# Moving the preparation of an RWKV segment into the doubling levels of the segment before it, on double-buffered tiles

**Profile.** How to read it: one execution, slowest core, us unless ns; L and a number is a source line. 1 busy time by engine, 2 the same in 40 slices (tenths; PEclk the granted TensorE clock), 3 DMA queues, 4 the chain that set the end, 5 groups by cost and what they waited for, 6 DMA issues and landing times.

```text
span 11172.5 us, 123519 instructions; the slowest of 8 cores (11084.8 to 11172.5 us)
## 1 busy us (share of the span) xinstructions
PE 5589.8 (50%) x29320; PEld 3443.3 (31%) x29320; DVE 3837.7 (34%) x8394; ACT 3662.0 (33%) x7844; POOL 1522.9 (14%) x3038
## 2 busy tenths in 40 slices
PE   2445544447445544457545444453764545544438
PEld 1134433413134433413200433442221024443323
DVE  1433333432433333331311333344232123333342
ACT  1144444322144444321112444443211134444421
POOL 0011111121011111121110111111111001111121
PEclk9666666668666666667755666666776556666669
DMA  7100000013100000013100000000221000000003
GB/s 137 25 1 1 1 2 1 2 29 58 25 1 1 1 1 1 1 31 74 31 0 1 1 1 1 1 1 1 49 37 19 0 1 1 1 1 1 1 16 70
DMA packets 38309, 175.44 MB, mean 16 GB/s; under 512 B 12016, under 2 KB 16880, under 8 KB 22640
## 3 DMA queue, kind: packets, MB, share of 16 engines
q0 software_dynamic: 22176, 143.21, 7.2%
q1 hardware_dynamic: 15440, 24.33, 0.7%
HBM read 296.56 MB, written 14.16 MB: 28 GB/s over the span
## 4 chain that ended last, share of the span: by engine, by line
PE 45%; DVE 17%; ACT 15%; issue 14%; DMA 4%; POOL 3%; DVEq 1%; ACTq 0%; POOLq 0%; SPq 0%
PE pb L146 40%; ACT t L166 7%; ACT L166 5%; DVE t L169 5%; DVE t L188 5%; POOL t L169 3%; PE pt L155 2%; PE pb L148 2%; ACT t L184 2%; DVE t L177 2%; DMA stg<-wmod 1%; DVE t L174 1%; PE pb L155 1%; DVE t L173 1%; DVE xT L177 1%
## 5 line engine op out<-in xcount | busy, mean ns | idle before, releaser
L146 PE MATMUL pb<-t 128*128 128x128 f32 (+1 forms) x12672 | 2139.8, 329 | 1.0 <-DVE t L169 0.5
L146 PEld LDWEIGHTS pb<-t 128*128 128x128 f32 x12672 | 1881.7, 202 | 174.2 <-issue 39.2
L184 ACT COPY t<-pb 128x256 f32<-128x256 f32 (+3 forms) x2576 | 932.0, 362 | 2618.9 <-DVE t L169 1158.4
L169 DVE TENSOR_TENSOR t<-pb,t 128x256 f32<-128x256 f32 (+1 forms) x2432 | 1048.2, 432 | 1426.9 <-PE pb L146 703.9
L146 PE MATMUL pb<-hT,stg 128*128 128x512 bf16 x4992 | 1257.6, 416 | 343.3 <-DMA stg<-win 190.7
L146 PE MATMUL pb<-t,onesbd 128*128 128x128 bf16 (+1 forms) x432 | 121.3, 281 | 2554.0 <-DVE t L177 1310.6
L146 PE MATMUL pb<-t,t 128*128 128x128 bf16 (+2 forms) x4656 | 890.3, 324 | 718.7 <-DVE t L169 432.1
L166 ACT ACT_TABLE_LOAD x791 | 1014.9, 1283 | 363.3 <-PE pb L146 114.9
L166 ACT ACTIVATE t<-pb 128x512 bf16<-128x512 f32 (+3 forms) x1008 | 506.3, 503 | 1869.7 <-PE pb L146 1801.4
L169 POOL TENSOR_TENSOR t<-zc,t 128x128 bf16<-128x128 bf16 x192 | 82.2, 428 | 5971.6 <-ACT t L166 5971.6
L188 DVE RECIPROCAL t<-t 128x128 f32<-128x128 f32 (+4 forms) x384 | 571.7, 1489 | 936.4 <-ACT t L166 848.5
(11 more groups left out here) (104 smaller groups left out, 4511.8 us busy)
## 6 DMA issues: line engine op xcount, KB each, us to landing
stg<-wgu POOLq DMA_DIRECT2D x44, 1024.0 KB, 7.8
stg<-win POOLq DMA_DIRECT2D x36, 1024.0 KB, 7.7
stg<-wmod POOLq DMA_DIRECT2D x24, 1024.0 KB, 10.8
stg<-wdn POOLq DMA_DIRECT2D x32, 704.0 KB, 6.0
stg<-wout POOLq DMA_DIRECT2D x8, 1024.0 KB, 11.6
xT<-xp SPq DMA_DIRECT2D x1, 4096.0 KB, 14.8
yp<-xT SPq DMA_DIRECT2D x1, 4096.0 KB, 12.3
xT<-xs SPq DMA_DIRECT2D x1, 4096.0 KB, 14.4
```

Of the source, the lines that this page charges most:

```text
L146: o = self.op("pe", lambda e: e.matmul(out, lhsT=lhsT, rhs=rhs, start=start, stop=stop), r, w, extra)
L169: return self.op(eng, lambda e: e.tensor_tensor(out=out, in0=in0, in1=in1, op=op), r, w)
L184: return self.op("act", lambda e: e.copy(out=out, in_=in_), r, w)
```

**Old kernel.**

| what | value |
|---|---|
| time, median of 2 runs | 11110.72 us (11095.84 to 11125.6) |
| profiled execution, its own time | 11173.54 us |
| its span | 11172.5 us |
| PE busy | 5589.8 us (50%) |
| PEld busy | 3443.3 us (31%) |
| DVE busy | 3837.7 us (34%) |
| ACT busy | 3662.0 us (33%) |
| of it table loads | 1014.9 us, 791 of 1283 ns |
| POOL busy | 1522.9 us (14%) |
| mean granted TensorE clock, slowest core | 0.663 |

**Computes.**

```python
def wkv_step(S, inp):
    r, w, k, v, a, b = inp
    sa = jnp.einsum('bhvk,bhk->bhv', S, a)
    S = S * w[:, :, None, :] + sa[..., None] * b[:, :, None, :] + v[..., None] * k[:, :, None, :]
    y = jnp.einsum('bhvk,bhk->bhv', S, r)
    return S, y

def rwkv_mix(r, k, v, xw, xa, xg, P, l, init_state):
    ...
    kk = heads(k * P['c_k_k'][l].astype(f32))
    kk = kk * lax.rsqrt(jnp.sum(kk * kk, axis=-1, keepdims=True) + 1e-12)
    ...
    for d in range(2):
        wlog = -jax.nn.softplus(-(P['c_w0'][l, d].astype(f32) + tw @ P['c_w_up'][l, d].astype(f32))) - 0.5
        decay = jnp.exp(-jnp.exp(wlog))
        a = jax.nn.sigmoid(P['c_a0'][l, d].astype(f32) + xa @ P['c_a_up'][l, d].astype(f32))
        kt = heads(k * (1.0 + (a - 1.0) * P['c_k_a'][l].astype(f32)))
        ah = heads(a)
        xs = tuple(jnp.moveaxis(t, 1, 0) for t in (rh, heads(decay), kt, vh, -kk, kk * ah))
        S_fin, y = lax.scan(wkv_step, init_state[:, d].astype(f32), xs, reverse=(d == 1))
        y_sum = y_sum + jnp.moveaxis(y, 0, 1)
        bonus = bonus + jnp.sum(rh * kt * r_k, axis=-1, keepdims=True) * vh
```

**Modification.** The preparation of the next segment is emitted between levels.

The preparation becomes a function of its own, `prep_piece`, for one pair of heads. AT, BT, KT, RT, RK and eL get a second buffer, and the segments of a layer, of both directions and all lanes, form one list. The pieces of the first segment are emitted before the loop; the three pieces of each later segment are emitted after the levels 0, 2 and 4 of the segment before it. All four matmuls of a piece now write PSUM bank 6, where before they wrote banks 4, 5, 6 and 4. The arithmetic is the same.

```diff
-        AT = [A([128, NSEG], BF16) for _ in range(3)]
-        BT = [A([128, NSEG], BF16) for _ in range(3)]
-        KT = [A([128, NSEG], BF16) for _ in range(3)]
-        RT = [A([128, NSEG], BF16) for _ in range(3)]
-        RK = [A([128, NSEG], BF16) for _ in range(3)]
-        eL = [A([128, NSEG], F32) for _ in range(3)]
+        AT = [[A([128, NSEG], BF16) for _ in range(3)] for _ in range(2)]
+        BT = [[A([128, NSEG], BF16) for _ in range(3)] for _ in range(2)]
+        KT = [[A([128, NSEG], BF16) for _ in range(3)] for _ in range(2)]
+        RT = [[A([128, NSEG], BF16) for _ in range(3)] for _ in range(2)]
+        RK = [[A([128, NSEG], BF16) for _ in range(3)] for _ in range(2)]
+        eL = [[A([128, NSEG], F32) for _ in range(3)] for _ in range(2)]
...
-        def seg(d, sgi, tagS):
+        def prep_piece(d, sgi, ps, pr):
             cols = slice(sgi * NSEG, (sgi + 1) * NSEG)
-            for pr in range(3):
+            if True:
                 tqn = ["tq%d" % i for i in range(8)]
                 kb.ts("dve", tq[0][:], CK[pr][:, cols], pv[:, b + 100 + pr:b + 101 + pr], None, ALU.mult,
                       r=zctok(3 + pr) + ["pv"], w=[tqn[0]])
                 kb.actf(t1b[:], tq[0][:], AF.Square, r=[tqn[0]], w=["t1b"])
-                kb.mm(PB[4][:, 0:NSEG], lhsT=onesbd[:], rhs=t1b[:], r=["t1b", "onesbd"], w=["pb4"])
-                kb.actf(tq[2][:], PB[4][:, 0:NSEG], AF.Sqrt, bias=1e-12, scale=1.0, r=["pb4"], w=[tqn[2]])
+                kb.mm(PB[6][:, 0:NSEG], lhsT=onesbd[:], rhs=t1b[:], r=["t1b", "onesbd"], w=["pb6"])
+                kb.actf(tq[2][:], PB[6][:, 0:NSEG], AF.Sqrt, bias=1e-12, scale=1.0, r=["pb6"], w=[tqn[2]])
                 kb.recip(tq[2][:], tq[2][:], r=[tqn[2]], w=[tqn[2]])
                 kb.tt("dve", tq[0][:], tq[0][:], tq[2][:], ALU.mult, r=[tqn[0], tqn[2]], w=[tqn[0]])
-                kb.mm(PB[5][:, 0:NSEG], lhsT=wlr[0:64, l, d, pr * 128:(pr + 1) * 128], rhs=CWA[0:64, cols],
-                      r=["wlr"] + zctok(9), w=["pb5"])
-                kb.actf(tq[3][:], PB[5][:, 0:NSEG], AF.Sigmoid, bias=pv[:, b + 88 + 3 * d + pr:b + 89 + 3 * d + pr],
-                        scale=1.0, r=["pb5", "pv"], w=[tqn[3]])
+                kb.mm(PB[6][:, 0:NSEG], lhsT=wlr[0:64, l, d, pr * 128:(pr + 1) * 128], rhs=CWA[0:64, cols],
+                      r=["wlr"] + zctok(9), w=["pb6"])
+                kb.actf(tq[3][:], PB[6][:, 0:NSEG], AF.Sigmoid, bias=pv[:, b + 88 + 3 * d + pr:b + 89 + 3 * d + pr],
+                        scale=1.0, r=["pb6", "pv"], w=[tqn[3]])
...
-                kb.actf(eL[pr][:], tq[4][:], AF.Exp, r=[tqn[4]], w=["eL%d" % pr])
+                kb.actf(eL[ps][pr][:], tq[4][:], AF.Exp, r=[tqn[4]], w=["eL%d_%d" % (pr, ps)])
...
-                kb.mm(PB[4][:, 0:NSEG], lhsT=onesbd[:], rhs=RK[pr][:], r=["RK%d" % pr, "onesbd"], w=["pb4"])
+                kb.tt("dve", BT[ps][pr][:], tq[2][:], tq[4][:], ALU.mult, r=[tqn[2], tqn[4]], w=["BT%d_%d" % (pr, ps)])
+                kb.tt("pool", KT[ps][pr][:], tq[7][:], tq[4][:], ALU.mult, r=[tqn[7], tqn[4]], w=["KT%d_%d" % (pr, ps)])
+                kb.stt(RK[ps][pr][:], CR[pr][:, cols], pv[:, b + 106 + pr:b + 107 + pr], tq[7][:], ALU.mult, ALU.mult,
+                       r=zctok(pr) + ["pv", tqn[7]], w=["RK%d_%d" % (pr, ps)])
+                kb.mm(PB[6][:, 0:NSEG], lhsT=onesbd[:], rhs=RK[ps][pr][:], r=["RK%d_%d" % (pr, ps), "onesbd"], w=["pb6"])
                 bt_ = "bsT%d_%d" % (pr, sgi)
                 if d == 0:
-                    kb.cp("act", bsT[:, pr, cols], PB[4][:, 0:NSEG], r=["pb4"], w=[bt_])
+                    kb.cp("act", bsT[:, pr, cols], PB[6][:, 0:NSEG], r=["pb6"], w=[bt_])
                 else:
-                    kb.tt("dve", bsT[:, pr, cols], bsT[:, pr, cols], PB[4][:, 0:NSEG], ALU.add, r=["pb4", bt_], w=[bt_])
+                    kb.tt("dve", bsT[:, pr, cols], bsT[:, pr, cols], PB[6][:, 0:NSEG], ALU.add, r=["pb6", bt_], w=[bt_])
+
+        def seg(d, sgi, ps, nxt):
+            cols = slice(sgi * NSEG, (sgi + 1) * NSEG)
...
                     if k < 5:
                         kb.cp("act", LVu[:, 0:256], bAB[:, 0:256], r=[bABn], w=[lvt])
+                if nxt is not None and k in (0, 2, 4):
+                    nxt[k // 2]()
...
 
         nlanes = 1 if roped else 4
+        chain = []
         for d in range(2):
             for lane in range(nlanes):
                 segs = list(range(8)) if roped else [2 * lane, 2 * lane + 1]
                 if d == 1:
                     segs = segs[::-1]
+                for j, sgi in enumerate(segs):
+                    chain.append((d, lane, sgi, j == 0, j == len(segs) - 1))
+
+        def pieces(i):
+            d_, lane_, sgi_, _, _ = chain[i]
+            return [(lambda pr_=pr_: prep_piece(d_, sgi_, i % 2, pr_)) for pr_ in range(3)]
+
+        for pfn in pieces(0):
+            pfn()
+        for i, (d, lane, sgi, first, last) in enumerate(chain):
+            if first:
                 kb.memset("dve", S32[:, :, :], 0.0, w=["S32"])
                 if roped:
                     kb.dma(S32[0:64, :, 0:64], st0_d[0:64, l, d, :, :], r=["S32"], w=["S32"])
                     kb.dma(S32[64:128, :, 64:128], st0_d[64:128, l, d, :, :], r=["S32"], w=["S32"])
                 kb.cp("dve", Sb[:, :, :], S32[:, :, :], r=["S32"], w=["Sb"])
-                for sgi in segs:
-                    seg(d, sgi, None)
-                    stage("rwkv_seg1")
-                if not roped:
-                    kb.dma(ost_d[0:64, l, lane, d, :, :], S32[0:64, :, 0:64], r=["S32"])
-                    kb.dma(ost_d[64:128, l, lane, d, :, :], S32[64:128, :, 64:128], r=["S32"])
+            nxt = pieces(i + 1) if i + 1 < len(chain) else None
+            seg(d, sgi, i % 2, nxt)
+            stage("rwkv_seg1")
+            if last and not roped:
+                kb.dma(ost_d[0:64, l, lane, d, :, :], S32[0:64, :, 0:64], r=["S32"])
+                kb.dma(ost_d[64:128, l, lane, d, :, :], S32[64:128, :, 64:128], r=["S32"])
```

More of the change, by code:

```diff
@@ L866, in seg @@
                 kb.tt("dve", tq[7][:], CK[pr][:, cols], tq[7][:], ALU.mult, r=zctok(3 + pr) + [tqn[7]], w=[tqn[7]])
-                kb.stt(AT[pr][:], tq[0][:], -1.0, tq[5][:], ALU.mult, ALU.mult, r=[tqn[0], tqn[5]], w=["AT%d" % pr])
-                kb.tt("pool", RT[pr][:], CR[pr][:, cols], eL[pr][:], ALU.mult, r=zctok(pr) + ["eL%d" % pr], w=["RT%d" % pr])
+                kb.stt(AT[ps][pr][:], tq[0][:], -1.0, tq[5][:], ALU.mult, ALU.mult, r=[tqn[0], tqn[5]], w=["AT%d_%d" % (pr, ps)])
+                kb.tt("pool", RT[ps][pr][:], CR[pr][:, cols], eL[ps][pr][:], ALU.mult, r=zctok(pr) + ["eL%d_%d" % (pr, ps)], w=["RT%d_%d" % (pr, ps)])
@@ L869, in seg @@
                 kb.tt("dve", tq[2][:], tq[0][:], tq[6][:], ALU.mult, r=[tqn[0], tqn[6]], w=[tqn[2]])
[L870 to L873, removed]
@@ L893, in seg @@
                 as3 = lambda t: t[:, :].rearrange("p (a b) -> p a b", b=64)
-                kb.tt("pool", as3(ATd), bc2(AT[pr][:, cs]), bd3, ALU.mult, r=["AT%d" % pr, "onesbd"], w=[sn[0]])
-                kb.tt("pool", as3(BTd), bc2(BT[pr][:, cs]), bd3, ALU.mult, r=["BT%d" % pr, "onesbd"], w=[sn[1]])
-                kb.tt("pool", as3(KTd), bc2(KT[pr][:, cs]), bd3, ALU.mult, r=["KT%d" % pr, "onesbd"], w=[sn[2]])
+                kb.tt("pool", as3(ATd), bc2(AT[ps][pr][:, cs]), bd3, ALU.mult, r=["AT%d_%d" % (pr, ps), "onesbd"], w=[sn[0]])
+                kb.tt("pool", as3(BTd), bc2(BT[ps][pr][:, cs]), bd3, ALU.mult, r=["BT%d_%d" % (pr, ps), "onesbd"], w=[sn[1]])
+                kb.tt("pool", as3(KTd), bc2(KT[ps][pr][:, cs]), bd3, ALU.mult, r=["KT%d_%d" % (pr, ps), "onesbd"], w=[sn[2]])
                 kb.tt("pool", as3(CVd), bc2(CV[pr][:, gcols]), bd3, ALU.mult, r=zctok(6 + pr) + ["onesbd"], w=[sn[3]])
-                kb.tt("pool", as3(RTd[u]), bc2(RT[pr][:, cs]), bd3, ALU.mult, r=["RT%d" % pr, "onesbd"], w=["RTd" + ut])
+                kb.tt("pool", as3(RTd[u]), bc2(RT[ps][pr][:, cs]), bd3, ALU.mult, r=["RT%d_%d" % (pr, ps), "onesbd"], w=["RTd" + ut])
                 kb.tr(PT[:, 0:128], ATd[:, :], identb[:], r=[sn[0], "identb"], w=["pt"])
@@ L977, in seg @@
                 for pr in range(3):
-                    kb.actf(S32[:, pr, :], stmp[:, pr * 128:(pr + 1) * 128], AF.Copy, scale=eL[pr][:, pc:pc + 1],
-                            r=["stmp", "eL%d" % pr], w=["S32"])
+                    kb.actf(S32[:, pr, :], stmp[:, pr * 128:(pr + 1) * 128], AF.Copy, scale=eL[ps][pr][:, pc:pc + 1],
+                            r=["stmp", "eL%d_%d" % (pr, ps)], w=["S32"])
                 kb.cp("dve", Sb[:, :, :], S32[:, :, :], r=["S32"], w=["Sb"])
         nlanes = 1 if roped else 4
+        chain = []
         for d in range(2):
```

**After the run.** Run time went up by 3.9%.

The changed kernel takes 11,569 us (median of 11 runs) against 11,101 us (median of 10): slower, the ratio is 1.0389 with a 95% interval of 1.0347 to 1.0432. In some runs of every kernel the cores of one die show a lower granted clock and take up to about 1% longer, which moves a median, so the fastest run of each is given too: 11,515 us against 11,095. The profiled execution of the changed kernel spans 11,517.3 us. On its page more TensorE time is spent on the same matmuls: the 12,672 f32 matmuls of the levels took 2139.8 us, 329 ns each, on the page of before, and take 2520.5 us, 365 ns each, now. ScalarE's table loads are the same 791.

The account below looks back on a forecast made before the run. Four serial stages take 98.9 us a segment; in program order TensorE waits through each piece, so nothing hides. Terms +2.9, +8.3 and -1.9 make +9.3 us, over 60 segments +558: 11,650 us, range 11,380 to 11,820.

Parts of the forecast that it names:

- The work did not hide: Pieces among the levels: program order makes TensorE wait through each, so the 35 us of preparation move there without hiding.
- The clock: Blocks of levels behind a piece: each starts at 1.2 GHz; 2.8 us lost in two, 2.7 in the sixth level: +8.3.
- The waits at a gap: Each piece: about 0.5 us for shared bank 6, about 0.5 more for the level's last VectorE add: +2.9 a segment.
- The units: Start of the units: GpSimd's copies and first transposes fit the scan's tail, so 2.1 us nearly vanish: -1.9 a segment.

**Why the prediction was right.**

The kernel became slower because nothing of the preparation ran beneath the levels, so that moving it brought no gain, and because each of the three gaps that it made lets TensorE's clock fall: the levels behind a gap start at 1.2 GHz. The clock accounts for 6.2 of the 6.9 us that a segment takes longer.

**The work did not hide.** The prediction said that each engine runs in program order and that the last matmul of a piece, which needs nearly the whole chain, stands ahead of the next level's matmuls, so the preparation would move into the levels without overlap. That held: the preparation left the place between two segments (37.5 us down to 0.4), and the stretch of the levels grew from 30.0 to 74.0 us. In each gap TensorE is busy for about 1 us of 12.5; in the first one shown it waits 1.42, 1.80, 1.89 and 6.51 us ahead of the four matmuls of the piece. With that one matmul and the copy behind it emitted a level later, the kernel took 11,225 us instead of 11,569, as three units of the next level then ran inside the wait. With the pieces cut into slices between the units, levels and preparation took 61.3 us instead of 74.3, and the kernel 10,917. The Trainium skill describes such streams, in "TensorE: Matmul & The Clock Gate", section "Architectural detail: the array is 16× 32×32, not 1× 128×128": ScalarE and VectorE are strictly first in, first out, and TensorE can draw weight loads ahead of matmuls that are under way. The trace agrees for the matmuls: those of the level stand behind the piece's last one, at 674.45 us, though TensorE was idle for 6.51 us before it.

**The clock, the main cause of the loss.** The prediction said that the clock falls in each gap and that every block of levels behind one starts again at 1.2 GHz, for 8.3 us a segment. This is the main cause: in the segment shown, the adds behind an idle gap come every 1.70 us, then every 0.88. With meaningless matmuls put into the same gaps the clock stayed at 1.00, the two levels behind the first gap took 10.38 us instead of 13.20, and the kernel took 11,191 us instead of 11,569, though it did more. The stretch of the levels, 73.97 us against 67.73 with the gaps filled, shows it as 6.2 us a segment, of the 6.9 that the change adds. The predicted size was too high by a third. In the one segment shown, the block behind the first gap loses 2.8 us against the same block with filled gaps (11.56 against 9.73 us from the first add to the last, and 0.93 more ahead of the first), the block behind the second gap 1.8, and level 5 about 2.6, where the prediction had 2.8, 2.8 and 2.7; that is 7.2 us. But this segment is not typical: over all 60, against the kernel with filled gaps, the three blocks lose 2.1, 1.4 and 2.5 us. So one term was mis-sized: I charged every restart with the 5.6 us at the low clock that I had read from one segment, and in most segments the clock comes back sooner, behind the second gap above all. Why it does so was not tested. The Trainium skill describes the fall and the slow start in the same page, section "HAM oscillation — how this bites in real kernels": in a loop of short bursts of matmuls with waits between them, every burst begins at half rate. Its case has waits on transfers; here they are waits on ScalarE and VectorE, and the trace agrees, with mean clocks of 0.80, 0.87 and 0.50 in the three blocks.

**The waits at a gap.** The prediction had 2.9 us a segment for the shared PSUM bank and for the drain of a level. With filled gaps, where the clock doesn't fall, the levels and the preparation among them take 67.73 us, so the preparation costs 67.73 - 30.04 = 37.7 us there, 2.6 more than the 35.06 us it took between two segments. With the pieces put back behind the scan the bank alone cost 1.1 us a segment in the same layer, so the drain has about 1.5, where I had 1.5 for each; that kernel took 11,126 us, no different from before. Over all four layers it shows only 0.3 us a segment for the bank, so the split between the two is uncertain, and their sum is better known.

**The units.** The prediction gave back 1.9 us, since the first copies and transposes of the next segment could be done during the scan. It was about right: the first mask of a segment now follows the scan's last cast within 0.4 us, where it came 37.5 us later before, of which the preparation proper was 35.1. So 2.1 to 2.4 us came back, and they nearly pay for the waits above. With the gaps filled a segment takes 100.17 us against 99.46 before: 0.7 us is what waits and units leave together, and the other 6.2 of the +6.9 us are the clock.

**The sum.** The forecast was +9.3 us a segment and 11,650 us, with a range of 11,380 to 11,820 (60 times 9.3 on top of the 11,111 us then known would be 11,669); it came to +6.9 and 11,569. The reasons and their signs were right, and 2.1 of the 2.4 us too many are the restart, charged at full length each time. That the time came closer than the term did is partly luck: the segments explain 410 to 416 us, the fastest runs differ by 420, and only the medians by 468.

**What I got wrong in the experiments.** With each piece cut into slices between the units of the levels, the kernel took 10,917 us, 2% less than before, where I had expected 14%. I had taken ScalarE's busy time for the bound. The chain of a piece through three engines, with four table loads of 1.28 us among the copies that the levels wait for, is still there, and from the last matmul of one piece to that of the next it took 22.0 us (677.53 to 699.53), where a piece alone took 11.7. How much of that a better placing of the slices would save was not tried. Two smaller misses: with all three pieces behind the last level the kernel took 11,257 us, 57 above my range, and with the pieces back behind the scan 11,126, 4 below it.

**What to carry to other kernels.**

Double buffers allow an overlap, they don't make one: with streams that run in order, look for the last instruction of the moved block on the busiest engine, see what it waits for, and put it behind the work that shall run meanwhile. Splitting a dense stretch of matmuls has a price of its own where the gaps are long enough for the clock to fall; read it from the first matmuls of a stretch that follows an idle one, and count it once for each gap. Where nothing can be put in front of the waits, leave such a chain, in which no engine is busy for long, in one piece: with the three pieces together behind the last level the kernel lost 1.2%, with a gap after every second level 3.9%.

**What the runs showed of the hardware.**

Added matmuls without a use (42 of 128x512 for each piece) made a kernel faster, from 11,569 to 11,191 us, by holding the granted clock at 1.00 through gaps of 12.7 us. And a restart does not always last the same: in one segment the adds behind the first gap were 1.70 us apart twice, behind the second gap once, and level 5, 5.9 us long, ran at a clock of 0.50 to its end. Over 60 segments the loss was 2.1 us behind the first gap and 1.4 behind the second, though both gaps and both blocks of levels hold the same work.
